# The scan's inputs reordered, with biases from a second matmul and sigmoids read from PSUM

**Trace summary.** How to read it: one execution, slowest core, us unless ns; L and a number is a source line. 1 busy time by engine, 2 the same in 40 slices (tenths; PEclk the granted TensorE clock), 3 DMA queues, 4 the chain that set the end, 5 groups by cost and what they waited for, 6 DMA issues and landing times. The chain is left out here.

```text
span 2168.4 us, 27110 instructions; the slowest of 8 cores (2154.3 to 2168.4 us)
## 1 busy us (share of the span) xinstructions
PE 1814.4 (84%) x11369; PEld 1510.8 (70%) x11369; DVE 1109.9 (51%) x1882; ACT 617.0 (28%) x912; POOL 132.3 (6%) x116
## 2 busy tenths in 40 slices
PE   5999999999999999999988699964168787755786
PEld 2588888888887888888876488762057777644565
DVE  4743443444534434438611256528956666435665
ACT  3611111021111110214412311144244444314554
POOL 0400000000000000000000000002411211001000
PEclk8999999999999999999999899957579999878899
DMA  9331131122221312301111321110000000039692
GB/s 294 109 117 60 57 107 59 68 88 78 88 70 66 118 59 68 97 30 36 44 59 49 106 70 36 68 73 0 0 2 2 2 2 2 6 111 336 230 297 93
DMA packets 43257, 176.39 MB, mean 81 GB/s; under 512 B 6112, under 2 KB 9984, under 8 KB 35712
## 3 DMA queue, kind: packets, MB, share of 16 engines
q1 hardware_dynamic: 43136, 174.66, 24.2%
HBM read 169.10 MB, written 5.54 MB: 81 GB/s over the span
## 5 line engine op out<-in xcount | busy, mean ns | idle before, releaser
L166 PE MATMUL ffn_ps<-h_lo,ffn_w_hi 128*128 128x512 f32 (+1 forms) x1184 | 418.8, 354 | 3.1 <-DVE ffn_w_lo L613 3.1
L167 PE MATMUL ffn_ps<-h_hi,ffn_w_lo 128*128 128x512 f32 (+1 forms) x1184 | 418.0, 353 | 0.0
L168 PE MATMUL ffn_ps<-h_hi,ffn_w_hi 128*128 128x512 f32 (+1 forms) x1184 | 417.5, 353 | 0.0
L166 PEld LDWEIGHTS ffn_ps<-h_lo,ffn_w_hi 128*128 128x128 f32 x1184 | 224.9, 190 | 34.3 <-DVE ffn_w_lo L613 3.4
L168 PEld LDWEIGHTS ffn_ps<-h_hi,ffn_w_hi 128*128 128x128 f32 x1184 | 224.6, 190 | 30.5
L167 PEld LDWEIGHTS ffn_ps<-h_hi,ffn_w_lo 128*128 128x128 f32 x1184 | 224.7, 190 | 30.3 <-issue 0.2
L743 DVE TENSOR_TENSOR ffn_a_whole<-ffn_a_whole,ffn_ps 128x512 f32<-128x512 f32 (+1 forms) x66 | 39.5, 599 | 351.2 <-PE ffn_ps L168 350.0
L756 DVE SCALAR_TENSOR_TENSOR first<-ffn_ps,gate,first 128x512 f32<-128x512 f32 (+1 forms) x264 | 170.5, 659 | 87.1 <-PE ffn_ps L168 87.0
L166 PE MATMUL ffn_ps<-ffn_a_lo,ffn_w_hi 128*128 128x512 f32 (+1 forms) x528 | 189.7, 359 | 19.2 <-DVE first L756 19.0
L167 PE MATMUL ffn_ps<-ffn_a_hi,ffn_w_lo 128*128 128x512 f32 (+1 forms) x528 | 188.1, 356 | 0.0
L168 PE MATMUL ffn_ps<-ffn_a_hi,ffn_w_hi 128*128 128x512 f32 (+1 forms) x528 | 188.0, 356 | 0.0
(11 more groups left out here) (388 smaller groups left out, 3204.7 us busy)
## 6 DMA issues: line engine op xcount, KB each, us to landing
ffn_raw<-in_w_ffn_dram SPq DMA_DIRECT2D x66, 512.0 KB, 4.7
first<-in_w_gu_dram SPq DMA_DIRECT2D x17, 1024.0 KB, 6.2
ffn_squares<-in_w_ada_late_dram SPq DMA_DIRECT2D x32, 512.0 KB, 3.7
row<-in_w_ada_late_dram SPq DMA_DIRECT2D x32, 512.0 KB, 3.7
ada_ada_w<-in_w_ada_dram SPq DMA_DIRECT2D x6, 2048.0 KB, 19.1
projection_raw<-in_w_rw_dram SPq DMA_DIRECT2D x15, 512.0 KB, 5.2
first<-in_w_gate_dram SPq DMA_DIRECT2D x6, 1024.0 KB, 18.8
first<-in_w_down_dram SPq DMA_DIRECT2D x6, 1024.0 KB, 6.7
```

Of the source, the lines that this page charges most:

```text
L166: pe.matmul(out, whi, alo, start=start, stop=False)
L167: pe.matmul(out, wlo, ahi, start=False, stop=False)
L168: return pe.matmul(out, whi, ahi, start=False, stop=stop)
```

**Starting point.**

| | us |
|---|---|
| time, median of 3 runs (lowest to highest) | 2189.01 (2182.66 to 2210.84) |
| the profiled execution's own time | 2170.2 |
| its span, slowest core | 2168.4 |
| PE busy in the span | 1814.4 (84%) |
| DVE busy | 1109.9 (51%) |
| ACT busy | 617.0 (28%) |
| POOL busy | 132.3 (6%) |
| TensorE's granted clock, by core | 0.928 to 0.931 |
| DVE busy, 1474.70 to 1571.30 us | 87.50 of 96.60 |
| PE busy, 1413.50 to 1474.70 us | 48.04 of 61.20 |

**Task.**

```python
wl = wl.reshape(B, T, 2, RW_DECAY_LORA)
al = al.reshape(B, T, 2, RW_AAA_LORA)
w_log = -jax.nn.softplus(-(w0 + einsum('btdr,drc->btdc', jnp.tanh(wl), w_up))) - 0.5
decay = jnp.exp(-jnp.exp(w_log))
a = jax.nn.sigmoid(a0 + einsum('btdr,drc->btdc', al, a_up))
kk = split_heads(k * k_k, RW_HEADS)
kk = kk * lax.rsqrt(jnp.maximum(jnp.sum(kk * kk, axis=-1, keepdims=True), 1e-12))
k_dir = k[:, :, None, :] * (1 + (a - 1) * k_a)
...
S_t = S_(t-1) diag(w_t) - (S_(t-1) kk_t)(kk_t * a_t)^T + v_t k_t^T ;  y_t = S_t r_t
```

**Change tried.** The up-projections' weights are loaded ahead of the values. TensorE transposes the two tables of biases (13 slots by 512 channels) once, VectorE copies them to SBUF, and each block of z gets a second matmul that adds the bias, with columns of the identity, broadcast along each slot, as its moving operand. ScalarE takes each sigmoid straight from the PSUM bank, block by block. The four w factors now stand between the sums of squares; tanh comes first on ScalarE; the four a factors come after the values' transposes, two of them ahead of the first turn of the inverse roots. Odd slots of the values are copied out by VectorE, even ones by ScalarE. All sigmoids come before the loop's exponentials. The exclusive sum is no longer formed by a subtraction: the exponential reads the inclusive sums one column back, and each slot's first column from the mid-slot sum in `small`.

```diff
@@ -1374,15 +1374,17 @@
         rest = ph.sb("rest", [P, HP])
         small = ph.sb("log_decays", [P, 3, HP, SLOTS])
         v_own = ph.sb("v_own", [P, HP, CH])
+        bias_t = ph.sb("bias_t", [SLOTS, 2, HP, P])
         bsum = ph.sb("bonus_in", [P, HP, CH])
         ps = ph.psum(8)
...
+        Z_BANKS, KK_BANK, V_BANK = 4, 4, 6
...
 
@@ -1395,10 +1397,10 @@
 
         @block.sync
         def _(sp):
+            sp.dma_start(wup[:], d_wup).then_inc(up_loaded, 16)
+            sp.dma_start(aup[:], d_aup).then_inc(up_loaded, 16)
             for hp in range(HP):
                 sp.dma_start(v_all[:, hp], k.d_values[hp]).then_inc(v_loaded, 16)
-            sp.dma_start(wup[:], d_wup).then_inc(up_loaded, 16)
-            sp.dma_start(aup[:], d_aup).then_inc(up_loaded, 16)
 
         @block.gpsimd
         def _(pool):
@@ -1408,42 +1410,57 @@
             for hp in range(HP - 1):
                 decayed(pool, hp)
 
+        def z_of(q, hp, b):
+            return NB * (HP * q + hp) + b
         @block.scalar
         def _(act):
-            for hp in range(HP):
-                act.activation(k.alpha[:, hp], k.kappa[:, hp], ACT.Square, scale=par("k_k", hp)).then_inc(sq_ready, 1)
-            act.wait_ge(kk_inv, 1)
-            act.activation(kk[:, 1], kk[:, 1], ACT.Sqrt).then_inc(kk_root, 1)
-            act.wait_ge(kk_root, 1)
-            for hp in range(HP):
-                act.copy(k.alpha[:, hp].rearrange("p (c h f) -> p c h f", h=2, f=HD),
-                         kk[:, 1, hp * 2 * SLOTS:(hp + 1) * 2 * SLOTS].rearrange("p (c h) -> p c h", h=2).unsqueeze(3).to_broadcast(
-                             [P, SLOTS, 2, HD])).then_inc(kk_rstd, 1)
-            act.activation(lora_w, lora_w, ACT.Tanh).then_inc(tanh_ready, 1)
-            for c in range(SLOTS):
-                act.wait_ge(vt_ready, c + 1)
-                act.copy(k.v_tok[:, c], ps[:, V_BANK + c % 2].rearrange("p (t f) -> p t f", f=P)).then_inc(vt_done, 1)
-            act.activation(k.gate_in, k.gate_in, ACT.Sigmoid)
-            act.wait_ge(rest_ready, 1)
-            def factor(hp):
-                for q, buf in enumerate((log_w, k.beta)):
-                    act.wait_ge(z_biased, NB * (2 * hp + q + 1))
-                    act.activation(buf[:, hp], buf[:, hp], ACT.Sigmoid).then_inc(sig_ready, 1)
-                act.wait_ge(sig_ready, 2 * (hp + 1))
+            def sigmoid(q, hp):
+                for b, (t0, tn) in enumerate(BL):
+                    i = z_of(q, hp, b)
+                    act.wait_ge(z_ready, i + 1)
+                    act.activation((log_w, k.beta)[q][:, hp, t0:t0 + tn], ps[:, i % Z_BANKS, 0:tn], ACT.Sigmoid).then_inc(
+                        sig_ready, 1)
+            def exact(hp):
+                act.wait_ge(sig_ready, NB * (HP + hp + 1))
                 if hp >= 2:
                     act.wait_ge(e_used, 3 * (hp - 1))
                 act.activation(e[:, hp % 2], k.beta[:, hp], ACT.Identity, bias=rest[:, hp:hp + 1],
                                scale=par("k_a", hp)).then_inc(ka_ready, 1)
 
-            factor(0)
+            act.activation(lora_w, lora_w, ACT.Tanh).then_inc(tanh_ready, 1)
+            for hp in range(HP):
+                act.activation(k.alpha[:, hp], k.kappa[:, hp], ACT.Square, scale=par("k_k", hp)).then_inc(sq_ready, 1)
+            for hp in range(HP):
+                sigmoid(0, hp)
+            act.activation(k.gate_in, k.gate_in, ACT.Sigmoid)
+            act.wait_ge(kk_inv, 1)
+            act.activation(kk[:, 1], kk[:, 1], ACT.Sqrt).then_inc(kk_root, 1)
+            act.wait_ge(kk_root, 1)
+            for c in range(0, SLOTS, 2):
+                if c < 2 * HP:
+                    hp = c // 2
+                    act.copy(k.alpha[:, hp].rearrange("p (c h f) -> p c h f", h=2, f=HD),
+                             kk[:, 1, hp * 2 * SLOTS:(hp + 1) * 2 * SLOTS].rearrange("p (c h) -> p c h", h=2).unsqueeze(3).to_broadcast(
+                                 [P, SLOTS, 2, HD])).then_inc(kk_rstd, 1)
+                act.wait_ge(vt_ready, c + 1)
+                act.copy(k.v_tok[:, c], ps[:, V_BANK].rearrange("p (t f) -> p t f", f=P)).then_inc(vt_even, 1)
+            act.wait_ge(vt_odd, SLOTS // 2)
+            act.wait_ge(rest_ready, 1)
+            sigmoid(1, 0)
+            exact(0)
+            for hp in range(1, HP):
+                sigmoid(1, hp)
             for hp in range(HP):
                 if hp + 1 < HP:
-                    factor(hp + 1)
+                    exact(hp + 1)
                 act.wait_ge(log_ready, hp + 1)
-                act.activation(log_w[:, hp], log_w[:, hp], ACT.Exp, scale=-KAPPA)
+                ee, before = slots(e[:, hp % 2]), slots(log_w[:, hp])
+                act.activation(before[:, :, 1:], ee[:, :, 0:CH - 1], ACT.Exp, scale=-KAPPA)
+                act.activation(before[:, :, 0], small[:, 0, hp], ACT.Exp, scale=KAPPA)
                 act.activation(k.rho[:, hp], e[:, hp % 2, S_OF * CH:L].rearrange("p (d t) -> p d t", t=CH), ACT.Exp,
                                scale=-KAPPA).then_inc(rho_ready, 1)
                 act.wait_ge(rho_ready, hp + 1)
@@ -1453,22 +1470,43 @@
 
         @block.tensor
         def _(pe):
+            def factor(q, hp):
+                up, src = ((wup, lora_w), (aup, lora_a))[q]
+                for b, (t0, tn) in enumerate(BL):
+                    i, n = z_of(q, hp, b), tn // CH
+                    if i >= Z_BANKS:
+                        pe.wait_ge(sig_ready, i - Z_BANKS + 1)
+                    out = ps[:, i % Z_BANKS, 0:tn]
+                    pe.matmul(out, up[:, hp * P:(hp + 1) * P], src[:, t0:t0 + tn], start=True, stop=False)
+                    pe.matmul(slots(out), bias_t[:, q, hp],
+                              k.ident[0:SLOTS, t0 // CH:t0 // CH + n].unsqueeze(2).to_broadcast([SLOTS, n, CH]), start=False,
+                              stop=True).then_inc(z_ready, 1)
+            for q, name in enumerate(("w0", "a0")):
+                for hp in range(HP):
+                    mm = pe.transpose(ps[0:SLOTS, V_BANK + q, hp * P:(hp + 1) * P], core(name, hp * SLOTS, SLOTS), k.ident[:])
+            mm.then_inc(bias_turned, 1)
+            pe.wait_ge(bias_ready, 2)
+            pe.wait_ge(dir_ready, 2)
+            pe.wait_ge(up_loaded, 32)
             for hp in range(HP):
+                factor(0, hp)
                 pe.wait_ge(sq_ready, hp + 1)
                 for c in range(SLOTS):
                     at = 2 * (hp * SLOTS + c)
-                    mm = pe.matmul(ps[:, 4, at:at + 2], k.alpha[:, hp, c * CH:(c + 1) * CH], k.same64[:, 0::HD], start=True, stop=True)
+                    mm = pe.matmul(ps[:, KK_BANK, at:at + 2], k.alpha[:, hp, c * CH:(c + 1) * CH], k.same64[:, 0::HD], start=True, stop=True)
             mm.then_inc(kk_sum, 1)
             pe.wait_ge(v_loaded, 16 * HP)
             for c in range(SLOTS):
                 if c >= 2:
-                    pe.wait_ge(vt_done, c - 1)
+                    pe.wait_ge((vt_even, vt_odd)[c % 2], c // 2)
                 for hp in range(HP):
                     mm = pe.transpose(ps[:, V_BANK + c % 2, hp * P:(hp + 1) * P], v_all[:, hp, c * CH:(c + 1) * CH], k.ident[:])
                 mm.then_inc(vt_ready, 1)
-            pe.wait_ge(vt_done, SLOTS)
-            pe.wait_ge(dir_ready, 2)
-            pe.wait_ge(up_loaded, 32)
+            pe.wait_ge(vt_even, (SLOTS + 1) // 2)
+            pe.wait_ge(vt_odd, SLOTS // 2)
+            factor(1, 0)
+            factor(1, 1)
             for hp in range(HP):
                 pe.wait_ge(kk_rstd, hp + 1)
                 for b, (t0, tn) in enumerate(BL):
@@ -1478,13 +1516,8 @@
                     for t in range(0, tn, P):
                         mm = pe.transpose(ps[:, V_BANK + i % 2, t:t + P], k.alpha[:, hp, t0 + t:t0 + t + P], k.ident[:])
                     mm.then_inc(kk_turned, 1)
-                for q, (up, src) in enumerate(((wup, lora_w), (aup, lora_a))):
-                    for b, (t0, tn) in enumerate(BL):
-                        i = NB * (2 * hp + q) + b
-                        if i >= 6:
-                            pe.wait_ge(z_biased, i - 5)
-                        pe.matmul(ps[:, i % 6, 0:tn], up[:, hp * P:(hp + 1) * P], src[:, t0:t0 + tn], start=True,
-                                  stop=True).then_inc(z_ready, 1)
+                if hp < 2:
+                    factor(1, 2 + hp)
             pe.wait_ge(kk_scaled, NB * HP)
             pe.wait_ge(bonus_in, HP)
             pe.matmul(ps[:, 7], k.same64[:], bsum[:].rearrange("p t c -> p (t c)"), start=True, stop=True).then_inc(
@@ -1501,18 +1534,24 @@
             c = Chain(dve, step)
             done, wait = c.done, c.wait
             ka0 = PAR["k_a"][0]
+            dve.wait_ge(bias_turned, 1)
+            for q in range(2):
+                dve.tensor_copy(bias_t[:, q], ps[0:SLOTS, V_BANK + q].rearrange("p (u f) -> p u f", f=P)).then_inc(bias_ready, 1)
```

(34 more changed lines are left out.)

**Forecast.** TensorE and ScalarE were taken to set the time up to the first product with e, then VectorE, taking turns with GpSimd. 24 us lost and 7 us gained made 17 us slower: 2204 us, between 2182 and 2226 us.

**Outcome.** New time over old: 1.0338, so slower.

The changed kernel is slower: 2262.64 us, the median of 4 runs (2253.72 to 2391.58), against 2199.93 us for the kernel before (2182.66 to 2238.70). Some executions of either kernel fell into a disturbed state of the chip and are left out of the ratio, which is 1.0338, with a 95% interval of 1.0272 to 1.0404.

A forecast was written before the change was run, and what follows sets the result against it.

The forecast's parts named there:

- The failing step: Decay factors ahead of the loop: second matmul doubles a factor from 2.96 to 5.7 us; sums save at best half of 22.34 us.
- The sums ended: First stretch: sums of squares, with four factors between them, end about 48 us into the stage, against 24 us.
- The transposes of the values: First stretch, behind the sums: the turned values and the copies take 14 us more.
- two rate factors: First stretch, after the turned values and copies: two of the rate's factors take 11 us.
- the rest: End of the first stretch: a third rate factor with the two turns takes about 11 us.
- first product with e: End of the first stretch: comes 85 us into the stage, against 61 us, so 24 us lost.
- the forecast's 17 us: Whole stage: 24 us lost ahead of the first product with e, 7 us gained behind it, 17 us slower.
- The loop over the four pairs of heads: Behind the first product with e: steps of 24 us where 26 us stood, 7 us less in all.
- The recorded case for a faster kernel: Whole stage: clock rises at once, sums take half, loop gains 20 us: 2180 us; faster by over 2% had chance 0.04.

**Why the prediction was wrong.**

The forecast was 2204 us, between 2182 and 2226 us; measured were 2262.64 us, 1.0338 of the kernel before. The direction was right. The range was missed, and one term of the sum is the reason.

**The failing step: the second matmul was priced as doubling a factor at full clock, to 5.7 us, with the sums of squares between the factors at a better clock than before.** A factor is the group of matmuls that multiplies one pair of heads' up-projection by its input, for the decay or for the rate. The second matmul, which adds the biases, feeds 13 of TensorE's 128 rows, and it was priced as though the clock took no notice. The main cause of the slowdown is that TensorE's granted clock stays at 0.50 in a stretch where it is busy without a break, because half of its matmuls feed 13 rows and alternate with matmuls of 128 rows. This was so on all 8 cores over the decay factors. In the rate factors, the first of which found the clock full, it varied by core: on one core it stayed at 1.00 through two factors (14.2 us) of the same alternating matmuls and was 0.97 in the other two, on the others it fell to 0.50 in one or more of them. Why it falls on one core and not on another is not shown. From the first decay factor to the last of the sums TensorE was busy for 76.1 of 76.1 us at 0.50. A factor with its biases took 13.4 us and not 5.7 us, and the four groups of sums 5.6 us each, as slow as before. The sums ended 83 us into the stage (forecast 48). The transposes of the values took the 14 us that were forecast, two rate factors 23 us in place of 11, and the rest 14 us in place of 11, so VectorE's first product with e, which ends the first stretch, came at 134 us (forecast 85).

The runs isolate it. With the biases' matmul padded to 128 rows with zeros, and nothing else changed for TensorE, the same work took 41.8 us in place of 76.1 us, the first product with e came after 84.9 us, and the kernel took 2205.08 us, 1.012 of before in place of 1.034. Leaving the second matmul out altogether gave a first stretch of 67.3 us. So of the 73 us that the first stretch lost against 61.0 us, 49 us go with feeding 13 rows in place of 128, 18 us are a second matmul of 128 rows, and 6 us are the rest of the change. Moving the sums of squares ahead of the factors left the clock at 0.50 for 54 of 54 us (1.029), so the sums between the factors are not what holds it down. Putting each factor's four biases' matmuls behind its four full ones let the clock rise in the full ones and fall behind the narrow ones (99.2 us, 1.013): that brings back 35 of the 49 us, and the other 14 us stay although the matmuls inside a group are no longer spaced out.

The 84.9 us with 128 rows meet the forecast of 85 us partly by luck. The decay factors took 7.4 to 8.4 us there and not 5.7 us, as the clock's mean was 0.81 over them, and all the sums 11.3 us, half of the 22.34 us of before and the best that the forecast had allowed; it had counted on about 17 us for them (48 us less 8 us of start and four factors of 5.7 us). The two errors cancel, and the sums ended 49 us into the stage (forecast 48). That 2205.08 us is close to the forecast's 2204 us says less, as the kernel before was faster in that session: the ratio was 1.012, and the forecast's 17 us are 0.8%.

A factor costs 7.8 us more than its 5.6 us with 128 rows at full clock. Of that, 6.2 us are the clock (13.4 us against 7.2 us for 13 rows at full clock). The other 1.6 us are the alternation between 13 and 128 rows, which spaces matmuls of 512 columns at 1.05 us where two of 128 rows are 0.86 us apart. In the trace a weight load at such a change starts with its matmul, and otherwise 0.42 us ahead of it; a load takes 0.19 us, the whole difference. Whether these uncovered loads also help to keep the clock down beside the narrow matmuls, no run separates.

The Trainium skill, in "TensorE: Matmul & The Clock Gate", section "Part 1: The HAM clock gate", ties the clock to how busy the engine has been: by default it is throttled, and activity releases it. Read as busy time, that would put the clock at full here; the trace has 100% busy for 76.1 us at 0.50, so the measurement decides. With the rows padded to 128 the same matmuls ran at a mean of 0.81, and the rate factors at 1.00 on all 8 cores.

**The loop over the four pairs of heads was right in its total and not in its steps.** The forecast took about 4.7 us of additions and 1.9 us of subtraction off VectorE for each pair, and put the loop at 7 us less, since VectorE would then take turns with GpSimd; measured were 9.2 us less (87.4 us against 96.6 us). For a step from one pair's product with e to the next's it had 24 us where 26 us stood. The three steps measured 12.6, 23.5 and 20.9 us, where 21.1, 26.9 and 16.5 us stood. So the first step, in which GpSimd is mostly idle, gave back 8.4 us, the second 3.4 us, and the third lost 4.4 us. What the forecast said of the mechanism held: VectorE met GpSimd sooner, and the scan took 7.10 us, of which 3.6 us are its own, for the second and third pair too, where before it did so for the last alone.

**The recorded case for a faster kernel** (about 2180 us, with a clock that rises at once, the sums of squares at half their time, and a loop that gains 20 us) failed on every condition: the clock stayed at 0.50, the sums took 5.6 us a pair, and the loop gained 9.2 us. Even without the second matmul the clock's mean was 0.70 over the decay factors and their sums, and the kernel came to 0.998 of before.

**The net.** The stage lost 73 us in its first stretch and gained 9 us in its loop, 64 us in sum, against the 17 us of the forecast. The second matmul as a whole is 67 us of it; without it the rest of the change is worth nothing measurable, 0.998 with an interval of 0.9953 to 1.0008.

**What to carry to other kernels.**

Before moving a small operation to TensorE as a matmul, look at how many rows it feeds. A group of matmuls with 13 rows took as long as one with 128 (3.0 against 2.9 us at full clock), and the stretch in which such matmuls alternate with full ones ran at half the clock for 76.1 us, at a busy share of 100%. Read the granted clock of a stretch, not only the busy time: 100% busy at 0.50 is the sign, and padding the contraction with zero rows (73 us lost became 24 us), or grouping the narrow matmuls behind the full ones (38 us), is a cheap test. And where VectorE and GpSimd take turns, price work taken from VectorE by what is left to overlap with GpSimd: the additions that read PSUM took 0.69 us for 512 columns with GpSimd at work and without, and taking them and the subtraction away brought VectorE sooner to work that had to wait for GpSimd, so that one step gained 3.4 us and the next lost 4.4 us.

**What the runs showed of the hardware.**

- Where matmuls with 13 of 128 rows alternate with full ones, a granted clock of 0.50 stays at 0.50 although TensorE has no idle time: for 76.1 us, and for 54.0 us with only factors and biases in them, on all 8 cores. A clock that is full when they begin mostly falls, but not always: core 1 kept 1.00 for 14.2 us of them. With 128 rows all rate factors ran at 1.00 on all 8 cores. The rows added hold zeros on both sides, so what counts is that they are fed, not their values.
- Matmuls of 2 columns go with a low clock too: 22.2 us of sums alone ran at 0.50, and with them between full factors, and no biases' matmul, the mean clock was 0.70.
- Alternating a 13-row with a 128-row matmul costs at the same clock: 2.11 us for two of 512 columns, against 1.72 us. The weight load at the change starts with its matmul and not ahead of it. Grouped, most of the cost is gone: a factor with its biases took 5.9 to 6.0 us at full clock, against 7.2 us alternating and 5.6 us with 128 rows in both.
